# Weights and operands moved by TensorE start 192 instead of 64 bytes past a multiple of 256

## The chip, the core and the metric

The kernel runs on one core of a Trainium2 chip. The metric is device time in microseconds (us), taken as the median of the runs shown. One further execution was profiled; rows of the trace come from that one. A partition is one of the 128 rows of the on-chip memory SBUF; "byte k of a tile" below always means byte k of the tile's stretch within a partition.

## What is computed

Two transformer blocks follow one another on 256 tokens of width 2048, all in float32. Cut to the products that matter here:

```
y = rmsnorm(x) @ w_in                       # 2048 x 7472, feeds the delta-rule and the RWKV mixers
h = x + mixers(y) @ w_out                   # 2048 x 2048
h = h + attention(rmsnorm(h) @ wq, mem @ wk, mem @ wv) @ wo
h = h + square(relu(rmsnorm(h) @ w_up)) @ w_down   # 2048 x 8192 and back
x = rmsnorm(h)
o = two_attentions(x @ w_in_2) @ w_out_2    # 2048 x 8192, 2048 x 2048
out = layer_norm(alpha * x + o)
```

## The kernel before, in words

All the large products are cut into 91 blocks of up to 512 weight columns (`BLOCKS`, from `block_table`). A block's weights arrive by DMA in slots of 4 x 128 rows (`weights_raw`, four slots, `sync_stream`). ScalarE copies them, half a slot at a time, into a rounded "head" (`scalar_split`, L688), and VectorE subtracts to get the "rest" (`vector_split`, L695). Each product is then the sum of three matmuls in the type fp32r: head by head, head by rest, rest by head (`tensor_block`, L734 and L737).

A matmul on TensorE has two inputs from SBUF. One is *loaded*: 128 columns are put into the array by a weight load. The other *moves*: its columns are streamed over what is loaded. Every matmul here has a weight load of its own, and the load for the next matmul runs while the one before streams.

There are two kinds of blocks:

- *Flipped* blocks (`flip=True`, L734): the weights are loaded, 128 columns of them, and 256 columns (tokens) of the operand move. These are all of `w_in`, `xattn_wk`, `xattn_wq`, `mlp_w_up` and six of every eight blocks of `w_in_2`.
- The others (L737): 128 tokens of the operand are loaded, and 512 weight columns move. These are `xattn_wv`, `w_out`, `xattn_wo`, `mlp_w_down`, two of every eight blocks of `w_in_2` (columns 4 and 5), and `w_out_2`.

Where things lie is written out by hand in `Program.tiles`. `Room.take(..., past=k)` moves a tile's start up to k bytes past a multiple of 256. The weight tiles and the two operand tiles are taken at a multiple of 256 with 16 elements (64 bytes) to spare. Each can so be used in two places: from element 0, or from element 16. `self.operand` is the operand pair seen from element 0, `self.moved` the same memory seen from element 16. `weights_on(b)` says from which element a block's weights lie in their tiles: 16 where the operand loaded is `self.moved` (the four blocks of `xattn_wv` and four of `w_in_2`), 0 everywhere else. The second operand pair (`self.second`, for `xattn_wq` and `mlp_w_up`) starts 64 bytes past a multiple of 256.

So before the change, in flipped blocks the loaded weights start at a multiple of 256 and the moving operand 64 bytes past one. In the other blocks both start at a multiple of 256, or both 64 bytes past one.

TensorE, ScalarE, VectorE and GpSimd each follow an order written out by hand (`ORDER`), in which the blocks' steps alternate with the small steps of the mixers and of the attentions. They meet through semaphores: `head_made`, `rest_made`, `used` (a half's matmuls are done, so its tiles are free) and `bank_read`.

Of the kernel before, what the change touches and what calls it, by code (L numbers as in the profile page):

```python
# [9 lines left out]
F32R = mybir.dt.float32r  # L10
# [5 lines left out]
P = 128  # L16
D = 2048
T = 256
NT = T // P
KT = D // P  # L20
SLOT_K = 4
COLS = 512
HALF_K, SLOTS, RING = 2, 4, 4
# [99 lines left out]
def block_table():  # L123
    out = []

    def add(weights, col, flip, row=0, cols=COLS, halves=8, kt=0, hidden=False):
        half = out[-1].half + out[-1].halves if out else 0
        out.append(Block(weights, col, row, cols, halves, kt, flip, hidden, half))

    add("w_in", LORA_COL, True, cols=3 * P)  # L130
    for part, c in IN_ORDER:
        add("w_in", c * COLS + (GDN_COLS if part == "rw" else 0), True)
    for c in range(4):
        add("xattn_wk", c * COLS, True)
    for c in range(4):
        add("xattn_wv", c * COLS, False)
    for c in range(4):
        add("w_out", c * COLS, False)
    for c in range(4):
        add("xattn_wq", c * COLS, True)  # L140
    for c in range(4):
        add("xattn_wo", c * COLS, False)
    for quarter in range(4):
        for c in range(4):
            add("mlp_w_up", quarter * D + c * COLS, True)
        for c in range(4):
            add("mlp_w_down", c * COLS, False, row=quarter * D, hidden=True)
    for part in range(2):
        for c in IN2_ORDER:
            add("w_in_2", (8 * part + c) * COLS, c not in (4, 5))  # L150
    for row, halves in ((0, 6), (12 * P, 2)):
        for c in range(4):
            add("w_out_2", c * COLS, False, row=row, halves=halves, kt=row // P)
    return out


BLOCKS = block_table()
# [170 lines left out]
class Room:  # L328
# [5 lines left out]
    def take(self, name, *shape, dt=F32, past=None):  # L334

        if past is not None:
            self.at += (past - self.at) % 256
        size = math.prod(shape[1:]) * (2 if dt == BF16 else 4)
        tile = self.nc.alloc_sbuf_tensor_at(name, list(shape), dt, offset=self.at)
        self.at = (self.at + size + 31) // 32 * 32  # L340
        self.top = max(self.top, self.at)
        return tile
# [26 lines left out]
class Program:  # L369
# [21 lines left out]
    def tiles(self, room):  # L391
        take = room.take

        at = room.at
        raw = [take(f"weights_raw{j}", P, SLOT_K * COLS + 16, past=0) for j in range(SLOTS)]
        room.at = at
        rest = [take(f"weights_rest{j}", P, SLOT_K * COLS + 16, dt=F32R, past=0) for j in range(SLOTS)]
        head = [take(f"weights_head{k}", P, HALF_K * COLS + 16, dt=F32R, past=0) for k in range(RING)]  # L400
        both = [take("operand_" + x, P, KT * T + 16, dt=F32R, past=0) for x in ("head", "rest")]
        place = lambda x, on, n: x[:, on:on + x.shape[1] - 16].rearrange("p (k n) -> p k n", n=n)
        self.raw, self.rest, self.head = ({on: [place(x, on, COLS) for x in tiles] for on in (0, 16)}
                                          for tiles in (raw, rest, head))
        self.operand, self.moved = ([place(x, on, T) for x in both] for on in (0, 16))
        self.cst = take("constants", P, N_CONST)
        self.par, self.mix_gain = take("parameters", P, 2 * P), take("norm_mix_columns", P, KT)
        self.junk = take("junk", P, D, dt=BF16)
        self.ss, self.rstd = take("square_sums", P, 4), take("rstd", P, 4)
        self.minus_half = take("minus_half", P, 16)  # L410
        self.diag = take("diagonals", P, NT, P)

        self.ln_scale = take("ln_scale", P, NT, 4, 32)
        self.sq_parts, self.norm_scale, self.rstd_wide = take("square_parts", P, NT, 4), take("norm_scales", P, 2, NT), take("rstd_wide", P, T)
        self.a_dt = take("a_log_dt_bias", P, 2, GDN_H)
        base = room.at

        self.lora = take("lora", P, 3, T)
        self.rbuf = take("rwkv_rkv", P, 24, T)
        silu = room.at  # L420
        self.before = [take(f"before_silu{g}", P, 2, T) for g in range(2)]
        self.y_out = [take(f"silu_out{c}", P, T) for c in range(4)]

        room.at = silu
        self.mem_part = [take(f"mem_quarter{k}", P, NT, COLS) for k in range(2)]
        self.filt, self.half_tanh = take("filtered", P, T), take("half_tanh", P, T)
        self.filt_w = take("filter_taps", P, 4, 4)
        mixing = room.at

        self.x_nat = take("x", P, NT, D)  # L430
        self.rows, self.mix_rows = take("parameter_rows", P, 2, P), take("norm_mix_rows", KT, P)
        self.t5, self.dil = take("t5_bias", 32, AH), take("dilated", 32, 4 * T)
        self.t5_tab = take("t5_table", AH, 2 * T)
        self.rpb, self.na_tab = take("rpb", AH, 7, 31), take("na_table", AH, 7, P)
        room.at = mixing
        self.mem_nat = take("mem", P, NT, D)

        room.at = mixing
        self.gdn_tiles(lambda name, *shape: take("gdn_" + name, P, *shape))
        self.rw_tiles(room, lambda name, *shape: take("rw_" + name, P, *shape))  # L440

        room.at = base
        self.h = take("h", P, NT, D)
        later = room.at

        self.second = (take("second_operand_head", P, KT, T, dt=F32R, past=64),
                       take("second_operand_rest", P, KT, T, dt=F32R, past=64))
        behind = room.at
        self.xk, self.xv, self.qh = take("xa_k_T", P, KT, T), take("xa_v", P, NT, D), take("xa_head_q_T", P, XD // P, T)
        self.e, self.e_T = take("xa_weights", P, NT, T), take("xa_weights_T", P, NT, T)  # L450
        self.mx, self.den = take("xa_max", P, NT), take("xa_sum", P, NT)

        room.at = behind
        self.relu = [take(f"mlp_relu{g}", P, 2, T) for g in range(2)]
        self.hid = [take("mlp_hidden_" + x, P, KT, T, dt=F32R, past=0) for x in ("head", "rest")]

        self.fin_gain = take("norm_final_rows", P, D)

        self.ln_gain, self.ln_rows = take("ln_gain_rows", P, D), take("ln_bias_and_gain", P, D)
        self.ln_stats, self.ln_mean_var = take("ln_stats", P, NT, D // COLS, 6), take("ln_mean_var", P, NT, 2)  # L460
        self.ln_scale_T = take("ln_scale_T", P, T)

        room.at = later
        half_w = AH * AD
        self.part = [dict(qk=take(f"att_qk_T_{n}", P, 16, T), v=take(f"att_v_{n}", P, NT, half_w),
                          g=take(f"att_gate_T_{n}", P, 8, T)) for n in "ab"]
        self.g_tanh = take("att_gate_tanh", P, 2, T)
        stats = [[take(f"att_{name}{k}", P, 2, NT) for name in ("max", "sum")] for k in range(2)]
        wide = lambda x: x.rearrange("p (a i) t -> p a i t", a=2)
        k_a = self.part[0]["qk"][:, 8:16, :]  # L470
        ps = self.ps

        self.sets = [(take("att_scores", P, 2, NT, T), take("att_weights_T", P, 2, NT, T), *stats[0],
                      [ps[k] for k in (2, 3, 2, 3, 4)]),
                     (wide(k_a[:, 0:4, :]), wide(k_a[:, 4:8, :]), *stats[1], [ps[k] for k in (5, 6, 5, 6, 7)])]
        assert room.top <= self.nc.sbuf_usable_end, room.top
# [55 lines left out]
    def semaphores(self):  # L532
# [90 lines left out]
                      for n, mask in (("dilated", (("add0",), ("add1",))), ("near0", (("add0", "mask0"), ("add1", "mask1"))),  # L623
                                      ("near1", (("add0", "mask0"), ("add1", "mask1"))))]

        tiles = lambda x, c: [f"{x}{c}{i}" for i in range(NT)]
        self.l_pool = marks("last_norm_gpsimd", "var", "rstd")
        self.l_dve = marks("last_norm_vector", *(x for c in range(4) for x in tiles("stat", c) + (tiles("gain", c) if c < 3 else [])),
                           "mean0", "mean1", *tiles("gain", 3), "scale",
                           *(f"y{c}{i}" for i in range(NT) for c in range(4)))  # L630
        self.l_pe = marks("last_norm_tensor", "turned", *(f"shift{c}{i}" for i in range(NT) for c in range(4)))
# [64 lines left out]

    def weights_on(self, b):

        return 0 if BLOCKS[b].flip or BLOCKS[b].hidden or self.operand_of(b) is not self.moved else 16

    def operand_of(self, b):
        if BLOCKS[b].hidden:
# [1961 lines left out]
```

How the kernel before makes its waits and increments, by code:

```python
    def sync_stream(self, first, last):  # L645
        sp = self.sp
        for l in range(first, last):
            yield l
            block, slot = BLOCKS[OF_HALF[2 * l]], l % SLOTS
            raw = self.raw[self.weights_on(OF_HALF[2 * l])][slot]
            part = 2 * l - block.half
            first = block.row + part * HALF_K * P
            rows = slice(first, first + SLOT_K * P)
            w = self.w[block.weights]
            if l >= SLOTS:
                sp.wait_ge(self.used, 2 * (l - SLOTS) + 2)
            if TABLES_FROM <= l < TABLES_FROM + 2 * AH and l % 2 == 0:
                self.sync_table((l - TABLES_FROM) // 2)
            if block.cols == COLS:
# [19 lines left out]
    def scalar_split(self, n):  # L679
        if n >= HALVES:
            return
        raw, head, _ = self.half_tiles(n)
        if n % 2 == 0:
            self.act.wait_ge(self.weights_arrived[n // 2 % SLOTS].sem, 16 * (n // 2 // SLOTS) + 32)
        if n >= RING:
            self.act.wait_ge(self.used, n - RING + 1)
        self.act.activation(head, raw, ACT.Copy).then_inc(self.head_made, 1)
# [1 line left out]
    def vector_split(self, n):  # L690
        if n >= HALVES:
            return
        raw, head, rest = self.half_tiles(n)
        self.dve.wait_ge(self.head_made, n + 1)
        self.dve.tensor_tensor(rest, raw, head.bitcast(F32), ALU.subtract).then_inc(self.rest_made, 1)
# [77 lines left out]
        def keep(g):  # L773
            self.act.wait_ge(*self.block_made(b, g))
            if wait:
                self.act.wait_ge(*wait(g))
            dst = to(g)
```

## Time and profile before

| | |
|---|---|
| median of 3 runs | 2378.31 us (2378.04 to 2379.12) |
| the profiled execution | 2377.69 us |
| its span, first to last instruction | 2376.4 us |
| mean granted clock of TensorE | 0.998 |
| TensorE matmul busy | 2338.5 us (98% of the span) |
| TensorE weight load busy | 2104.9 us (89%) |
| VectorE / ScalarE / GpSimd busy | 58% / 45% / 7% |
| DMA | 414.78 MB, mean 175 GB/s |

A matmul's own duration is no measure of pace, because matmuls overlap: the next starts long before the one before has drained. The pace is the distance from one matmul's start to the next one's. It is read by counting starts in a stretch of the trace.

### The profile page before, as it was taken

What the parts mean: (1) busy time and instruction counts of PE and PEld (TensorE: products, weight loads), DVE (VectorE), ACT (ScalarE), POOL (GpSimd) and SP (SyncE); (2) the same over time, 40 slices, a digit from 0 to 9 for tenths busy, and PEclk for the clock granted to TensorE, in tenths of its full rate; (3) what the DMA queues carried; (4) which work ended last, traced back from release to release, by engine and by line L of the source; (5) the groups of instructions that cost most, each with busy time, mean ns of one, the idle gap of its engine ahead of it and who ended that gap; (6) DMA issues with size and microseconds to landing.
All of it is one profiled execution on the core that took longest, in us unless ns stands there. A gap on an engine that the chain in (4) does not pass through costs nothing.

```text
span 2376.4 us, 42745 instructions
## 1 busy us (share of the span) xinstructions
PE 2338.5 (98%) x18613; PEld 2104.9 (89%) x18613; DVE 1373.3 (58%) x1986; ACT 1064.9 (45%) x1648; POOL 159.6 (7%) x199
## 2 busy tenths in 40 slices
PE   7999999999999999999999999999999999999998
PEld 7999999988887788998998998998997999989986
DVE  5478675665566455445545445445455556657676
ACT  5445444444443344344443443443444445445452
POOL 0010212211221000000010000000000000000000
PEclk9999999999999999999999999999999999999999
DMA  6545444524443486435655555565555555565653
GB/s 243 179 146 183 141 148 158 169 92 133 140 134 121 146 282 204 158 125 189 220 184 193 191 189 192 187 194 192 183 194 177 186 183 189 179 201 174 181 181 124
DMA packets 233399, 414.78 MB, mean 175 GB/s; under 512 B 28449, under 2 KB 49588, under 8 KB 232052
## 3 DMA queue, kind: packets, MB, share of 16 engines
q1 hardware_dynamic: 213900, 385.39, 50.6%
q10 hardware_dynamic: 19312, 26.65, 3.3%
q8 instruction: 146, 2.39, 0.4%
q14 instruction: 41, 0.34, 0.0%
HBM read 401.43 MB, written 18.44 MB: 177 GB/s over the span
## 4 chain that ended last, share of the span: by engine, by line
PE 95%; DVE 3%; ACT 1%; issue 1%; DMA 0%; POOL 0%; SPq 0%; ACTq 0%; DVEq 0%; POOLq 0%
PE bank L734 48%; PE bank L737 32%; PE bank L1578 1%; PE bank L1588 1%; PE bank L1585 1%; PE bank L2014 1%; DVE weights_rest L695 1%; PE bank L2030 1%; ACT weights_head L688 1%; PE bank L1905 1%; PE bank L2022 1%; PE bank L1921 1%; PE bank L1289 1%; PE bank L1283 1%; PE bank L1561 1%
## 5 line engine op out<-in xcount | busy, mean ns | idle before, releaser
L695 DVE TENSOR_TENSOR weights_rest<-weights_raw,weights_head 128x1024 fp32r<-128x1024 f32 (+1 forms) x696 | 848.3, 1225 | 694.5 <-ACT weights_head L688 693.6
L688 ACT ACTIVATE weights_head<-weights_raw 128x1024 fp32r<-128x1024 f32 (+1 forms) x696 | 735.2, 1057 | 1017.7 <-PE bank L734 541.7
L734 PE MATMUL bank<-operand_head,weights_head 128*128 128x256 f32 x1968 | 578.5, 294 | 4.1 <-DVE weights_rest L695 2.2
L734 PE MATMUL bank<-operand_head,weights_rest 128*128 128x256 f32 x1968 | 548.8, 279 | 0.0
L734 PE MATMUL bank<-operand_rest,weights_head 128*128 128x256 f32 x1968 | 548.7, 279 | 0.0
L734 PEld LDWEIGHTS bank<-operand_head,weights_head 128*128 128x128 f32 x1968 | 369.2, 188 | 26.0 <-issue 10.7
L734 PEld LDWEIGHTS bank<-operand_rest,weights_head 128*128 128x128 f32 x1968 | 369.7, 188 | 0.5
L734 PEld LDWEIGHTS bank<-operand_head,weights_rest 128*128 128x128 f32 x1968 | 369.5, 188 | 0.0
L734 PE MATMUL bank<-second_operand_head,weights_head 128*128 128x256 f32 x1280 | 359.7, 281 | 0.0
L734 PE MATMUL bank<-second_operand_rest,weights_head 128*128 128x256 f32 x1280 | 357.5, 279 | 0.0
L734 PE MATMUL bank<-second_operand_head,weights_rest 128*128 128x256 f32 x1280 | 357.1, 279 | 0.0
L737 PE MATMUL bank<-weights_head,operand_head 128*128 128x512 f32 x640 | 256.2, 400 | 1.2 <-DVE h L796 0.6
L737 PE MATMUL bank<-weights_head,operand_rest 128*128 128x512 f32 x640 | 249.7, 390 | 0.0
L737 PE MATMUL bank<-weights_rest,operand_head 128*128 128x512 f32 x640 | 249.6, 390 | 0.0
L734 PEld LDWEIGHTS bank<-second_operand_head,weights_head 128*128 128x128 f32 x1280 | 240.4, 188 | 0.6
L734 PEld LDWEIGHTS bank<-second_operand_head,weights_rest 128*128 128x128 f32 x1280 | 240.3, 188 | 0.0
L734 PEld LDWEIGHTS bank<-second_operand_rest,weights_head 128*128 128x128 f32 x1280 | 239.7, 187 | 0.4
L737 PE MATMUL bank<-weights_head,mlp_hidden_head 128*128 128x512 f32 x512 | 199.6, 390 | 0.0
L737 PE MATMUL bank<-weights_head,mlp_hidden_rest 128*128 128x512 f32 x512 | 199.3, 389 | 0.0
L737 PE MATMUL bank<-weights_rest,mlp_hidden_head 128*128 128x512 f32 x512 | 199.2, 389 | 0.0
L737 PEld LDWEIGHTS bank<-weights_head,operand_head 128*128 128x128 f32 x640 | 120.1, 188 | 30.5 <-issue 3.2
L737 PEld LDWEIGHTS bank<-weights_head,operand_rest 128*128 128x128 f32 x640 | 120.1, 188 | 25.7
(393 smaller groups left out, 2351.2 us busy)
## 6 DMA issues: line engine op xcount, KB each, us to landing
weights_raw<-in_w_in_dram SPq DMA_DIRECT2D x120, 1024.0 KB, 5.2
weights_raw<-in_mlp_w_up_dram SPq DMA_DIRECT2D x64, 1024.0 KB, 5.1
weights_raw<-in_mlp_w_down_dram SPq DMA_DIRECT2D x64, 1024.0 KB, 5.0
weights_raw<-in_w_out_dram SPq DMA_DIRECT2D x32, 1024.0 KB, 5.1
weights_raw<-in_xattn_wk_dram SPq DMA_DIRECT2D x16, 1024.0 KB, 6.2
weights_raw<-in_xattn_wv_dram SPq DMA_DIRECT2D x16, 1024.0 KB, 5.5
weights_raw<-in_xattn_wq_dram SPq DMA_DIRECT2D x16, 1024.0 KB, 5.0
weights_raw<-in_xattn_wo_dram SPq DMA_DIRECT2D x16, 1024.0 KB, 5.0
```

The source lines that it names most:

```text
L688: self.act.activation(head, raw, ACT.Copy).then_inc(self.head_made, 1)
L695: self.dve.tensor_tensor(rest, raw, head.bitcast(F32), ALU.subtract).then_inc(self.rest_made, 1)
L734: m = pe.matmul(bank[:, o:o + T], w[:, k, c * P:(c + 1) * P], x[:, kt, :], **kw)
L737: m = pe.matmul(bank[:, :], x[:, kt, g * P:(g + 1) * P], w[:, k, :], **kw)
L1283: m = pe.matmul(b1[r, i * C:(i + 1) * C], self.level[l % 2][r, i, :], self.xq[r, 0, i, :], start=True, stop=True)
L1289: pe.matmul(b2[r, i * C:(i + 1) * C], self.xq[r, 1, i, :], self.yy[r, i, :], start=True, stop=True)
L1561: m = pe.matmul(bank[halves[s], (2 * i + kind) * P:(2 * i + kind + 1) * P], x[c, cols], ar[c, i, :, halves[s]], start=True, stop=True)
L1578: m = pe.matmul(bx[r, n * C:(n + 1) * C], self.lvr[l % 2][r, n, :], self.xr[r, n, :], start=True, stop=True)
L1585: pe.matmul(by[r, n * C:(n + 1) * C], self.qr[r, n, :], self.yr[r, n, :], start=True, stop=True)
L1588: m = pe.matmul(by[r, (4 + n) * C:(5 + n) * C], self.yr[r, n, :], self.qr[r, n, :], start=True, stop=True)
L1905: m = pe.matmul(b0[:, i * T:(i + 1) * T], self.qh[:, c, i * P:(i + 1) * P], self.xk[:, n * (XD // P) + c, :], start=c == 0, stop=c == XD / ...
L1921: m = pe.matmul((b2, b3)[c // 2][:, (c % 2) * T:(c % 2 + 1) * T], self.xv[:, k, at:at + P], self.e_T[:, k, :], start=k == 0, stop=k == NT - 1)
```

## The change

Every place where a moving operand began at element 16 (64 bytes) of its tile becomes element 48 (192 bytes): the second view of weights and operands, the room kept for it, `weights_on`, and the start of the second operand pair. Nothing else is edited: no instruction is added, removed or reordered.

```diff
-        raw = [take(f"weights_raw{j}", P, SLOT_K * COLS + 16, past=0) for j in range(SLOTS)]
+        raw = [take(f"weights_raw{j}", P, SLOT_K * COLS + 48, past=0) for j in range(SLOTS)]
         room.at = at
-        rest = [take(f"weights_rest{j}", P, SLOT_K * COLS + 16, dt=F32R, past=0) for j in range(SLOTS)]
-        head = [take(f"weights_head{k}", P, HALF_K * COLS + 16, dt=F32R, past=0) for k in range(RING)]
-        both = [take("operand_" + x, P, KT * T + 16, dt=F32R, past=0) for x in ("head", "rest")]
-        place = lambda x, on, n: x[:, on:on + x.shape[1] - 16].rearrange("p (k n) -> p k n", n=n)
-        self.raw, self.rest, self.head = ({on: [place(x, on, COLS) for x in tiles] for on in (0, 16)}
+        rest = [take(f"weights_rest{j}", P, SLOT_K * COLS + 48, dt=F32R, past=0) for j in range(SLOTS)]
+        head = [take(f"weights_head{k}", P, HALF_K * COLS + 48, dt=F32R, past=0) for k in range(RING)]
+        both = [take("operand_" + x, P, KT * T + 48, dt=F32R, past=0) for x in ("head", "rest")]
+        place = lambda x, on, n: x[:, on:on + x.shape[1] - 48].rearrange("p (k n) -> p k n", n=n)
+        self.raw, self.rest, self.head = ({on: [place(x, on, COLS) for x in tiles] for on in (0, 48)}
                                           for tiles in (raw, rest, head))
-        self.operand, self.moved = ([place(x, on, T) for x in both] for on in (0, 16))
+        self.operand, self.moved = ([place(x, on, T) for x in both] for on in (0, 48))
...
-        self.second = (take("second_operand_head", P, KT, T, dt=F32R, past=64),
-                       take("second_operand_rest", P, KT, T, dt=F32R, past=64))
+        self.second = (take("second_operand_head", P, KT, T, dt=F32R, past=192),
+                       take("second_operand_rest", P, KT, T, dt=F32R, past=192))
...
-        return 0 if BLOCKS[b].flip or BLOCKS[b].hidden or self.operand_of(b) is not self.moved else 16
+        return 0 if BLOCKS[b].flip or BLOCKS[b].hidden or self.operand_of(b) is not self.moved else 48
```

## Rows read from the trace of the kernel before

**Rows 1.** The page's part 1: busy time, share of the span, instructions.

```profile
PE 2338.5 (98%) x18613; PEld 2104.9 (89%) x18613; DVE 1373.3 (58%) x1986; ACT 1064.9 (45%) x1648; POOL 159.6 (7%) x199
```

**Rows 2.** The page's part 4: the chain that ended last, by engine and line.

```profile
PE 95%; DVE 3%; ACT 1%; issue 1%; DMA 0%; POOL 0%; SPq 0%; ACTq 0%; DVEq 0%; POOLq 0%
PE bank L734 48%; PE bank L737 32%; PE bank L1578 1%; PE bank L1588 1%; PE bank L1585 1%; PE bank L2014 1%; DVE weights_rest L695 1%; PE bank L2030 1%; ACT weights_head L688 1%; PE bank L1905 1%; PE bank L2022 1%; PE bank L1921 1%; PE bank L1289 1%; PE bank L1283 1%; PE bank L1561 1%
```

**Rows 3.** The page's part 5, TensorE: count | busy us, mean ns | idle before.

```profile
L734 PE MATMUL bank<-operand_head,weights_head 128*128 128x256 f32 x1968 | 578.5, 294 | 4.1 <-DVE weights_rest L695 2.2
...
L734 PE MATMUL bank<-second_operand_head,weights_head 128*128 128x256 f32 x1280 | 359.7, 281 | 0.0
...
L737 PE MATMUL bank<-weights_head,operand_head 128*128 128x512 f32 x640 | 256.2, 400 | 1.2 <-DVE h L796 0.6
...
L737 PE MATMUL bank<-weights_head,mlp_hidden_head 128*128 128x512 f32 x512 | 199.6, 390 | 0.0
```

**Rows 4.** Windows, line L734: stretch, us, matmuls busy (count), loads, clock, DMA share, GB/s.

```profile
1163.00:1164.00 1.00, 1.00 (x11) 1.00 (x10) 1.00 1.02 385
1163.00:1205.00 42.00, 42.00 (x359) 42.00 (x358) 1.00 0.60 193
```

**Rows 5.** The same view, line L734, three earlier and later stretches.

```profile
190.00:191.00 1.00, 1.00 (x11) 1.00 (x10) 1.00 0.11 36
190.00:203.00 13.00, 13.00 (x117) 13.00 (x116) 1.00 0.64 192
...
2139.00:2140.00 1.00, 1.00 (x11) 1.00 (x10) 1.00 0.17 61
2139.00:2144.00 5.00, 5.00 (x47) 5.00 (x46) 1.00 0.08 22
```

**Rows 6.** Timeline: start us, duration us, engine, line, operation; after a mixer's step.

```profile
609.26 0.39 PE L734 MATMUL bank<-operand_head,weights_head 128*128 128x256 f32 x1
609.37 0.19 PEld L734 LDWEIGHTS bank<-operand_rest,weights_head 128*128 128x128 f32 x1
609.49 0.28 PE L734 MATMUL bank<-operand_rest,weights_head 128*128 128x256 f32 x1
...
609.60 0.28 PE L734 MATMUL bank<-operand_head,weights_rest 128*128 128x256 f32 x1
```

**Rows 7.** Windows, line L737: first pair of `w_in_2`, second of `mlp_w_down`.

```profile
1909.00:1910.00 1.00, 1.00 (x6) 0.84 (x5) 1.00 0.99 270
1909.00:1927.00 18.00, 18.00 (x81) 14.92 (x80) 1.00 0.65 206
...
1257.00:1258.00 1.00, 1.00 (x7) 0.81 (x6) 1.00 0.65 188
1257.00:1275.00 18.00, 18.00 (x82) 14.88 (x81) 1.00 0.60 201
```

**Rows 8.** Timeline of TensorE in `xattn_wv`, between two steps of a mixer.

```profile
788.72 0.39 PE L737 MATMUL bank<-weights_rest,operand_head 128*128 128x512 f32 x1
...
789.65 0.40 PE L737 MATMUL bank<-weights_head,operand_rest 128*128 128x512 f32 x1
```

**Rows 9.** Waits: engine, line, waited for: us in total, times, longest.

```profile
ACT weights_head L688 <- PE bank L734: 541.7, 329, 5.3
...
ACT weights_head L688 <- PE bank L737: 441.8, 270, 5.1
```

**Rows 10.** The page's part 6: DMA issues, count, KB each, median us to landing.

```profile
weights_raw<-in_w_out_dram SPq DMA_DIRECT2D x32, 1024.0 KB, 5.1
weights_raw<-in_xattn_wk_dram SPq DMA_DIRECT2D x16, 1024.0 KB, 6.2
weights_raw<-in_xattn_wv_dram SPq DMA_DIRECT2D x16, 1024.0 KB, 5.5
```

**Rows 11.** Groups by line, ScalarE, in 1909 to 1924, then in 1257 to 1272.

```profile
L688 ACT ACTIVATE weights_head<-weights_raw 128x1024 fp32r<-128x1024 f32 x6 | 6.4, 1061 | 10.0 <-PE bank L737 10.0
...
L688 ACT ACTIVATE weights_head<-weights_raw 128x1024 fp32r<-128x1024 f32 x5 | 5.3, 1061 | 8.4 <-PE bank L737 8.4
```

## The prediction, made before the changed kernel ran

> **What bounds the kernel now.** First the busy times: TensorE is busy 98% of the span, and no other engine more than 58% [rows 1]. Next the chain that ended last: 95% of it is TensorE, 48% of the span on L734 alone (flipped blocks) and 32% on L737 (the others) [rows 2]. So the end is set by how fast one matmul starts after another. In the groups of TensorE the idle time before these lines is a few us in all [rows 3], so nothing outside TensorE holds them up. L734 has 3 x 1,968 + 3 x 1,280 = 9,744 matmuls; L737 has 3 x 640 + 3 x 512 = 3,456 [rows 3].
>
> The pace comes from the windows. Two windows with the same start are subtracted, so that the matmuls cut by the first edge fall out. In `mlp_w_up` 359 - 11 = 348 starts fall in 41 us: 117.8 ns a matmul [rows 4]. In a block of `w_in`, 117 - 11 = 106 starts fall in 12 us: 113.2 ns; in one of `w_in_2`, 36 in 4 us, 111 ns with a count's uncertainty of 3 [rows 5]. The granted clock is 1.00 (2.4 GHz) in all of them. That is the point of this case: the same instruction, with its operands in the same places modulo 256, has **two settled paces**, 4.6 ns apart. A stretch keeps its pace from one half to the next. Differences of start times over the timeline show the slow one for some 8,500 flips and the fast one for some 600; the other 600 stand next to another line's step ([rows 6] is one of these).
>
> What sets the slow pace? After a mixer's step a weight load started at 609.37, 0.11 us after its predecessor's matmul, so it had little company; the matmul that needed it started at 609.49 [rows 6]. A load with little beside it so takes 0.12 us (0.11 to 0.13 by the rounding) from its start to its matmul, which is the whole of the slow pace. The flips look bound by their loads, and the loads' addresses don't change.
>
> **The change part by part.** It adds and removes no instruction. The sum is made against the profiled execution, 2377.69 us (span 2376.4), which lies 0.6 us under the median of the runs, 2378.31.
>
> (1) *Flips, 9,744 matmuls.* The moving operand goes from 64 to 192 bytes past 256; the loaded weights stay at 0. No row shows a flip at another distance, so the cost per matmul is bounded by nearby rows. Downwards: all of them at the fast pace, -4.6 ns. Upwards: one more step of the same size, +4.6 ns. Between them I take the middle, no change at the slow pace, because it equals a load with little beside it [rows 4, 6], and that can't depend on where the operand lies. [...] If the 600 lose it: 600 x 4.6 ns = +2.8 us. I take half, **+1.4 us**.
>
> The Trainium skill ("TensorE: Matmul & The Clock Gate", section "Step-by-step: what each phase is for") says that TensorE has two independent read ports, one for each operand, so that a load takes nothing from a running matmul. By it the place is indifferent and the time stays at 2377.7; two paces for one placing [rows 4, 5] show that something besides the operands' lengths counts, so I don't lean on it. The same page ("Back-to-back issue gap") gives 256/2.4 + 2.5 = 109.2 ns; neither pace reaches that, and with all flips there the time would be about 2302, an estimate from that page that nothing here supports.
>
> (2) *Blocks whose operand is `self.moved` and loaded: 4 of `xattn_wv`, 4 of `w_in_2`.* They are 8 x 8 x 2 x 2 x 3 = 768 matmuls of 512 columns. Both inputs move on by 128 bytes, their distance stays 0. In `w_in_2` (both at 64) 81 - 6 = 75 start in 17 us; in `mlp_w_down` (both at 0) 82 - 7 = 75 in 17 us [rows 7]: 226.7 ns either way. So **0**. The bound above is an unsettled stretch: four starts from 788.72 to 789.65, 232.5 ns [rows 8], so 768 x 5.8 ns = 4.5 us. Below I allow the same.
>
> (3) *What fills those tiles.* The slots of these eight blocks are written 192 bytes past by 8 x 4 = 32 DMAs on SP's queue. Landing takes 5.5 us at 64 (`xattn_wv`), against 5.1 and 6.2 at 0 [rows 10], so the place doesn't show. Cover: ScalarE's split waits for TensorE to free a head tile, 541.7 + 441.8 us in all [rows 9], with slots loaded ahead. Without that cover 32 x 0.4 us = 13 us would be at stake. Splits take 1,061 ns at 64 and at 0 alike [rows 11]. **0**.
>
> (4) *Everything placed behind.* The padded sizes round up to the same multiples of 256 (8,256 and 8,384 bytes both to 8,448; 4,160 and 4,288 to 4,352; the first operand tile 16,448 and 16,576 to 16,640), so weights and operands start where they did. Only what follows, from the constants to the tiles ahead of `mlp_hidden`, moves on by 128 bytes, all together, so distances among these tiles hold. The small matmuls number 18,613 - 9,744 - 3,456 = 5,413 [rows 1, 3]. I take **0**; with one step of 4.6 ns each, 25 us either way would be the far bound.
>
> Sum: 2377.7 + 1.4 = 2379.1 for an execution like the profiled one, and 2379.7 for the median.
>
> **The rivals.** *A. The fast pace takes over.* If at 192 the two streams fall in step wherever they start, 8,500 flips gain 4.6 ns: -39 us, **2339**. For it: the fast pace is a state that lasts [rows 5], so it needs only to be reached; a different distance changes which starting moments lead to it. Against it: at 64 it is reached rarely, and a load alone takes 0.12 us [rows 6].
>
> *B. The streams collide more (slower).* The walk of the moving operand over 1,024 bytes and that of the load over 512 may get in each other's way at 192 more often than at 64. The price is one more step on the 8,500 and two on the 600: 39 + 5.5 = 44.6 us, **2423**. For it: L737 shows that unsettled stretches lie 5.8 ns above settled ones [rows 7, 8]. Against it: the slow pace already equals a load with little beside it. It decides from the point where a flip's walk lasts longer than the 117.8 ns that its load needs; below that, extra collisions are hidden.
>
> *C. The distance does nothing.* Loads bind at both and the fast stretches come as often as now: **2378.3**. It lies within my forecast's own range and is counted there.
>
> **How the numbers follow.** A measurement of this kernel tells about 0.2% (4.8 us) from no change. My forecast with C has 0.40, its own range 2374 to 2384. Rival A or a part of it has 0.30, rival B or a part of it 0.30. Neither can be left out with 2 in 10, so the range runs from A to B: 2338 to 2424. The parts (2) to (4) fit inside that.
>
> **What would show it.** Right: the windows of `mlp_w_up` still count about 348 starts in 41 us, those of L737 75 in 17 us, and the fast stretches of `w_in` are shorter or gone. A: 362 starts in those 41 us. B: 335. Part (2) fails if `w_in_2`'s 512-column blocks leave 226.7 ns; part (3) if ScalarE's split begins to wait for DMA; part (4) if the mixers' lines grow in the chain. The prediction is wrong if the flips' pace is set not by the load but by how the two streams meet: then 117.8 ns is as much a matter of the 64 bytes as 113.2 is.

## The result, and the profile after

The changed kernel takes **2364.07 us** (median of 4 executions, 2362.80 to 2366.84) against 2378.72 us of the kernel before in the same comparison: a ratio of 0.9939, interval 0.9925 to 0.9953, 14.6 us less. The forecast was 2379.7, so the likeliest case failed; the time lies between it and rival A. The profiled execution has a span of 2363.1 us, 13.3 us under that of before.

The page's part 1 and part 4 (chain that ended last, by engine and by line), kernel after:

```profile
PE 2324.4 (98%) x18613; PEld 2091.3 (88%) x18613; DVE 1372.3 (58%) x1986; ACT 1065.1 (45%) x1648; POOL 159.7 (7%) x199
...
PE 94%; DVE 3%; ACT 2%; issue 1%; DMA 0%; POOL 0%; ACTq 0%; SPq 0%; DVEq 0%; POOLq 0%
PE bank L734 47%; PE bank L737 32%; PE bank L1578 1%; DVE weights_rest L695 1%; PE bank L1588 1%; PE bank L1585 1%; ACT weights_head L688 1%; PE bank L2014 1%; PE bank L2030 1%; PE bank L1905 1%; PE bank L2022 1%; PE bank L1921 1%; PE bank L1289 1%; PE bank L1283 1%; PE bank L877 0%
```

TensorE's busy time fell by 14.1 us and L734 went from 48 to 47% of the chain; L737 stayed at 32%, and VectorE, ScalarE and GpSimd are as busy as before [rows 1, 2]. So the gain lies in the flips, the matmuls of the flipped blocks (L734). Which flips, the windows say (line L734: stretch, us, matmuls busy (count), loads, clock, DMA share, GB/s). First a stretch of `w_in` in the kernel before, which was not among the rows ahead:

```profile
97.00:98.00 1.00, 1.00 (x11) 1.00 (x10) 1.00 0.22 84
97.00:112.00 15.00, 15.00 (x130) 15.00 (x129) 1.00 0.49 151
```

Then the kernel after: the same stretch, and two stretches of `mlp_w_up`:

```profile
97.00:98.00 1.00, 1.00 (x11) 1.00 (x11) 1.00 0.00 0
97.00:112.00 15.00, 15.00 (x134) 15.00 (x134) 1.00 0.58 191
...
1163.00:1164.00 1.00, 1.00 (x11) 1.00 (x11) 1.00 0.00 0
1163.00:1205.00 42.00, 42.00 (x359) 42.00 (x359) 1.00 0.56 178
1335.00:1336.00 1.00, 1.00 (x11) 1.00 (x10) 1.00 0.00 0
1335.00:1376.00 41.00, 41.00 (x351) 41.00 (x350) 1.00 0.56 180
```

In `w_in` 119 starts in 14 us (117.6 ns) became 123 (113.8 ns): the slow pace became the fast one. In `mlp_w_up` there are still 359 - 11 = 348 starts in 41 us, exactly as before [rows 4], and 340 in the 40 us of the later stretch (339 before). The granted clock is 1.00 throughout, so it has no part in this.

The differences of start times of all flips give the account. Between 112 and 115 ns (fast) there were 607 and are now 3,989; between 116 and 122 ns (slow) there were 8,537 and are now 5,034. 3,382 flips x 4.4 ns (the two groups' means, 117.8 less 113.4) = 14.9 us. The sums of the differences between neighbouring flips, by weights: `w_in` 335.8 to 330.1 us, `w_in_2` 270.0 to 264.2, `xattn_wq` 90.9 to 89.2, `xattn_wk` 88.8 to 87.8, `mlp_w_up` 361.3 to 361.3. Together that is -14.2 us; the other start differences changed by +0.8. The sum, -13.4 us, stands against -13.3 of the span.

The rest stayed. Windows of L737 (after: `mlp_w_down`, then the blocks of `w_in_2` that lie at 192) answer to [rows 7]:

```profile
1257.00:1258.00 1.00, 1.00 (x6) 0.84 (x5) 1.00 0.50 193
1257.00:1275.00 18.00, 18.00 (x81) 14.92 (x80) 1.00 0.55 186
2000.00:2001.00 1.00, 1.00 (x6) 0.83 (x5) 1.00 0.62 115
2000.00:2018.00 18.00, 18.00 (x81) 14.91 (x80) 1.00 0.61 192
```

75 starts in 17 us in both, 226.7 ns as before. The splits' waits (engine, line, waited for: us in total, times, longest) and the landing of the weights (the page's part 6), kernel after:

```profile
ACT weights_head L688 <- PE bank L734: 530.9, 328, 5.3
ACT weights_head L688 <- PE bank L737: 441.8, 270, 5.1
```

```profile
weights_raw<-in_w_out_dram SPq DMA_DIRECT2D x32, 1024.0 KB, 5.0
...
weights_raw<-in_xattn_wv_dram SPq DMA_DIRECT2D x16, 1024.0 KB, 5.2
```

ScalarE's split still waits above all for TensorE [rows 9]; its waits for the weights' DMAs sum to 19.3 us, against 17.6 before. The DMAs that now write at 192 (`xattn_wv`) land in 5.2 us, against 5.5 at 64 before; those of `w_out`, at 0, in 5.0 [rows 10].

### The profile page after: what moved, and what is told of

Read it like the earlier page. It is cut to its first block, busy times and chain, and to the rows that moved or that the text cites. A ratio compares the mean times of both kernels' runs of the same rounds, so it can differ in the third digit from the quotient of the medians.

```text
span 2363.1 us, 42745 instructions
## 1 busy us (share of the span) xinstructions
PE 2324.4 (98%) x18613; PEld 2091.3 (88%) x18613; DVE 1372.3 (58%) x1986; ACT 1065.1 (45%) x1648; POOL 159.7 (7%) x199
## 4 chain that ended last, share of the span: by engine, by line
PE 94%; DVE 3%; ACT 2%; issue 1%; DMA 0%; POOL 0%; ACTq 0%; SPq 0%; DVEq 0%; POOLq 0%
PE bank L734 47%; PE bank L737 32%; PE bank L1578 1%; DVE weights_rest L695 1%; PE bank L1588 1%; PE bank L1585 1%; ACT weights_head L688 1%; PE bank L2014 1%; PE bank L2030 1%; PE bank L1905 1%; PE bank L2022 1%; PE bank L1921 1%; PE bank L1289 1%; PE bank L1283 1%; PE bank L877 0%
## 5 line engine op out<-in xcount | busy, mean ns | idle before, releaser
L734 PE MATMUL bank<-operand_head,weights_head 128*128 128x256 f32 x1968 | 575.5, 292 | 4.4 <-DVE weights_rest L695 2.4
L734 PE MATMUL bank<-operand_rest,weights_head 128*128 128x256 f32 x1968 | 547.2, 278 | 0.0
L734 PE MATMUL bank<-operand_head,weights_rest 128*128 128x256 f32 x1968 | 546.6, 278 | 0.0
L734 PEld LDWEIGHTS bank<-operand_head,weights_head 128*128 128x128 f32 x1968 | 370.6, 188 | 26.4 <-issue 10.7
L734 PEld LDWEIGHTS bank<-operand_rest,weights_head 128*128 128x128 f32 x1968 | 370.5, 188 | 0.5
L734 PEld LDWEIGHTS bank<-operand_head,weights_rest 128*128 128x128 f32 x1968 | 370.0, 188 | 0.0
L734 PE MATMUL bank<-second_operand_head,weights_head 128*128 128x256 f32 x1280 | 360.7, 282 | 0.0
L734 PE MATMUL bank<-second_operand_rest,weights_head 128*128 128x256 f32 x1280 | 359.0, 280 | 0.0
L734 PE MATMUL bank<-second_operand_head,weights_rest 128*128 128x256 f32 x1280 | 359.0, 280 | 0.0
L737 PE MATMUL bank<-weights_head,operand_head 128*128 128x512 f32 x640 | 256.2, 400 | 1.2 <-DVE h L796 0.6
L737 PE MATMUL bank<-weights_head,operand_rest 128*128 128x512 f32 x640 | 249.7, 390 | 0.0
L737 PE MATMUL bank<-weights_rest,operand_head 128*128 128x512 f32 x640 | 249.6, 390 | 0.0
L734 PEld LDWEIGHTS bank<-second_operand_head,weights_rest 128*128 128x128 f32 x1280 | 245.0, 191 | 0.0
L734 PEld LDWEIGHTS bank<-second_operand_head,weights_head 128*128 128x128 f32 x1280 | 240.5, 188 | 0.6
L734 PEld LDWEIGHTS bank<-second_operand_rest,weights_head 128*128 128x128 f32 x1280 | 240.3, 188 | 0.3
L737 PE MATMUL bank<-weights_head,mlp_hidden_head 128*128 128x512 f32 x512 | 199.5, 390 | 0.0
L737 PE MATMUL bank<-weights_head,mlp_hidden_rest 128*128 128x512 f32 x512 | 199.2, 389 | 0.0
L737 PE MATMUL bank<-weights_rest,mlp_hidden_head 128*128 128x512 f32 x512 | 199.2, 389 | 0.0
L737 PEld LDWEIGHTS bank<-weights_head,operand_head 128*128 128x128 f32 x640 | 120.1, 188 | 30.5 <-issue 3.2
L737 PEld LDWEIGHTS bank<-weights_head,operand_rest 128*128 128x128 f32 x640 | 120.1, 188 | 25.7
```

The source lines that it names most:

```text
L734: m = pe.matmul(bank[:, o:o + T], w[:, k, c * P:(c + 1) * P], x[:, kt, :], **kw)
L737: m = pe.matmul(bank[:, :], x[:, kt, g * P:(g + 1) * P], w[:, k, :], **kw)
```

## The experiments

"Distance" below means: place of the moving operand less place of the loaded one, modulo 256 bytes. In the flips it was 64 before and is 192 after. The expectations name theories by letters: **M**, the pace belongs to the moving stream and its place only chooses between two paces; **M2**, the moving operand's place alone decides; **D, D2**, the distance decides; **S**, the second operand pair makes the gain; **E**, the way in decides which pace a stretch takes; **O**, `mlp_w_up` has something of its own; **B**, a load has a time of its own below the paces seen. "Before" below is the kernel before in the same comparison. In windows two stretches with the same start are subtracted, as above; fences of windows have the columns named above.

### Which of the two edits makes the gain

`operand_only`: the first pair and the weights that move over it at 192, the second pair left at 64.

```diff
-        self.second = (take("second_operand_head", P, KT, T, dt=F32R, past=192),
-                       take("second_operand_rest", P, KT, T, dt=F32R, past=192))
+        self.second = (take("second_operand_head", P, KT, T, dt=F32R, past=64),
+                       take("second_operand_rest", P, KT, T, dt=F32R, past=64))
```

> Only the first operand pair and the weights that move over it go to 192; the second pair stays at 64. Theory M (the pace of a flip belongs to the moving stream, and the place decides which of the two paces a stretch falls into): the gain is made block by block, so the gains of w_in, xattn_wk and w_in_2 stay (5.7 + 1.0 + 5.8 us by sums of start distances before and after) and that of xattn_wq goes: about 2366. Rival S (the second pair's place, or the shift of the tiles behind it, makes the gain): about 2378.

Measured: 2365.96 us, ratio 0.9947 (0.9931 to 0.9964).

`second_only`: the kernel before with the last two lines of the diff above at 192.

> Only the second operand pair (xattn_wq, mlp_w_up) goes to 192. Theory M: xattn_wq alone gains, 1.7 us: about 2377, and mlp_w_up keeps 348 starts in 41 us. Rival S: about 2364.

Measured: 2377.36 us, ratio 0.9992 (0.9982 to 1.0001); `mlp_w_up` counts 340 starts in 40 us. M's sums hold to a microsecond, S falls: nearly all of the gain is made by the blocks that move the first pair, and what lies behind the second pair is indifferent. One thing M didn't foresee: in `operand_only` `xattn_wq` too is 0.9 us shorter (90.9 to 90.0), with its operand still at 64.

### Other distances: 0 and 128

```diff
...
-        self.operand, self.moved = ([place(x, on, T) for x in both] for on in (0, 16))
+        self.operand, self.moved = ([place(x, on, T) for x in both] for on in (0, 32))
...
```

`all_at_128` is the change with 32 elements (128 bytes) in each place of it, `all_at_0` the same with 0.

> Everything that was moved to 192 lies at 128 in place of it. Theory M: both paces exist here too, 113.3 and 117.8 ns and no third one; how often each is entered is not foretold, so 2339 to 2382. Rival D (the distance between the loaded and the moving stream sets the pace by how often they meet): at 128, half of 256, a pace that neither 64 nor 192 shows, or one pace throughout.

> Nothing is moved past a multiple of 256: loaded and moving operand both begin at 0. Theory M: again only the paces 113.3 and 117.8 ns in flips, 226.7 ns in the other blocks, time 2339 to 2382. Rival D: loaded and moving streams in step with each other meet most here, so a pace above 117.8 ns; with one more step of 4.6 ns on the flips, above 2420.

Measured: 2392.89 us at 128, ratio 1.0064 (1.0049 to 1.0079); 2399.17 us at 0, ratio 1.0088 (1.0073 to 1.0103). Windows of `mlp_w_up`, `all_at_128`:

```profile
1335.00:1336.00 1.00, 1.00 (x11) 1.00 (x10) 1.00 0.88 291
1335.00:1376.00 41.00, 41.00 (x344) 41.00 (x343) 1.00 0.57 185
```

and `all_at_0`:

```profile
1335.00:1336.00 1.00, 1.00 (x11) 1.00 (x10) 1.00 1.03 403
1335.00:1376.00 41.00, 41.00 (x344) 41.00 (x343) 1.00 0.59 187
```

333 starts in 40 us in both, 120.1 ns. The start differences in `mlp_w_up` show how: at 0 there is one pace, 120 ns, in 3,053 of 3,067; at 128 they run through values from 115 to 123. So there are more than two paces, and M falls in that form. D is right in kind, but not with its size at 0: 21 us were lost, not the 42 and more that it named.

### Is it the distance, or the place of the moving operand?

Both runs load the flips' weights at 128 in place of 0. `loads128_moving64` is the kernel before with that; its distance is that of the changed kernel. `loads128_moving192` is the changed kernel with that; its distance is that of the kernel before.

```diff
...
-        return 0 if BLOCKS[b].flip or BLOCKS[b].hidden or self.operand_of(b) is not self.moved else 16
+        return 32 if BLOCKS[b].flip else 0 if BLOCKS[b].hidden or self.operand_of(b) is not self.moved else 16
```

> The flips' loaded weights go from 0 to 128; the moving operand stays at 64. The distance from load to moving operand is that of the changed kernel (192 modulo 256), the place of the moving operand that of the kernel before. Theory D2 (the distance decides which pace is entered): like the changed kernel, about 2364, fast pace in some 40% of the flips. Theory M2 (the place of the moving operand alone decides): like before, about 2378, fast pace in 6%. Either way mlp_w_up at 117.8 ns.

> Loads at 128 and moving operand at 192: the distance of the kernel before (64), the place of the changed kernel. D2: like before, about 2378. M2: like the changed kernel, about 2364.

Measured: 2365.73 us, ratio 0.9941 (0.9926 to 0.9955), and 2379.04 us, ratio 0.9999 (0.9990 to 1.0009). Windows of `w_in` and `mlp_w_up` in `loads128_moving64`:

```profile
97.00:98.00 1.00, 1.00 (x12) 1.00 (x11) 1.00 0.00 0
97.00:112.00 15.00, 15.00 (x135) 15.00 (x134) 1.00 0.52 166
...
1163.00:1164.00 1.00, 1.00 (x11) 1.00 (x10) 1.00 1.04 408
1163.00:1205.00 42.00, 42.00 (x373) 42.00 (x372) 1.00 0.59 192
```

and of `w_in` in `loads128_moving192`:

```profile
97.00:98.00 1.00, 1.00 (x11) 1.00 (x10) 1.00 0.94 365
97.00:112.00 15.00, 15.00 (x130) 15.00 (x129) 1.00 0.50 166
```

These two runs decide. With not one moving operand shifted, loads alone moved by 128 bytes bring the whole gain (123 starts in 14 us, as after); with the moving operand at 192 and the loads moved too, nothing is gained (119, as before). D2 holds, M2 falls: between these places the distance counts, and neither place by itself. The tiles that are loaded are also written 128 bytes further on in both runs, by DMA, ScalarE and VectorE; the changed kernel gains the same without that, and `loads128_moving192` gains nothing with it, so it isn't the cause. And 64 less 128 acts like 192, while 64 and 192 differ: so far as these places go, the distance counts modulo 256 and not modulo 128.

The last two rows of the first fence show more: 362 starts in 41 us, so here the first group of `mlp_w_up` (its first four blocks of 16) ran at the fast pace, which it had neither before nor after. Its later groups kept 117.8 ns. The expectation had 117.8 for all of them.

### Is the slow pace the time of a load?

Three runs of the kernel before with less work in each flip; the first matmul into a bank stays whole. `move224` and `move192` leave out the last 32 or 64 tokens of the products, `load64` half of their rows. The first diff is that of `move224` (`move192` has 64 in place of 32), the second that of `load64`; the line added makes the flips' line L735.

```diff
-                        m = pe.matmul(bank[:, o:o + T], w[:, k, c * P:(c + 1) * P], x[:, kt, :], **kw)
+                        e = T if kw["start"] or (half, k, a) == (0, 0, 0) else T - 32
+                        m = pe.matmul(bank[:, o:o + e], w[:, k, c * P:(c + 1) * P], x[:, kt, 0:e], **kw)
```

```diff
-                        m = pe.matmul(bank[:, o:o + T], w[:, k, c * P:(c + 1) * P], x[:, kt, :], **kw)
+                        e = P if kw["start"] or (half, k, a) == (0, 0, 0) else P // 2
+                        m = pe.matmul(bank[0:e, o:o + T], w[:, k, c * P:c * P + e], x[:, kt, :], **kw)
```

> Of the kernel before; flips move 224 columns in place of 256, except the first matmul of each bank (the last 32 tokens of the flipped products are left out). Theory M (the moving stream sets the slow pace): the pace falls by about 32 columns x 0.44 ns = 14 ns, to 99 to 104 ns: 2230 to 2250. The prediction's step (the slow pace is the time of a load): still 117.8 ns in mlp_w_up and about 2378.

> Of the kernel before; flips load 64 weight columns in place of 128, except for the first matmul of each bank (half of the rows of the flipped products are left out); all 256 columns of the operand still move. Theory M: still 117.8 ns in mlp_w_up, about 2378. The prediction's step (loads bind): the load takes less, so the pace falls to 113.3 ns or below, 2340 or less.

> Of the kernel before; flips move 192 columns in place of 256, except the first matmul of each bank (the last 64 tokens of the flipped products are left out). With 224 columns the settled starts lay 109 ns apart at the least, where 32 columns less than 256 at 0.44 ns each would give 99. Theory B (a load has a time of its own, about 109 ns, and binds below that): 109 ns again, about 2290 to 2330. Rival: the columns count on, 85 to 95 ns, 2100 to 2200.

Measured, one execution each: 2328.32 us (`move224`), 2364.46 (`load64`) and 2324.05 (`move192`), beside 2379.44 (first two) and 2378.81 of before. Windows of `mlp_w_up`, `move224`:

```profile
1335.00:1336.00 1.00, 1.00 (x11) 1.00 (x11) 1.00 0.91 268
1335.00:1376.00 41.00, 41.00 (x369) 41.00 (x369) 1.00 0.63 204
```

`move192`:

```profile
1335.00:1336.00 1.00, 1.00 (x11) 1.00 (x11) 1.00 0.07 29
1335.00:1376.00 41.00, 41.00 (x369) 41.00 (x368) 1.00 0.58 188
```

`load64`:

```profile
1335.00:1336.00 1.00, 1.00 (x11) 1.00 (x10) 1.00 0.36 66
1335.00:1376.00 41.00, 41.00 (x354) 41.00 (x353) 1.00 0.58 186
```

With the same loads of 128 columns the starts lie 40/358 = 111.7 ns apart in `move224` and `move192`, so a load doesn't need 117.8 ns: the prediction's step is refuted, and neither its 2378 us nor M's 2230 to 2250 came. M's 99 to 104 ns don't come either: 64 columns less bring no more than 32 less. (These are means: 64 of the 3,067 start differences of `mlp_w_up` in `move192` are 89 to 91 ns.) Something that doesn't depend on the moving columns holds the mean at some 112 ns, just under the fast pace. The load is the candidate (theory B, whose 109 ns was a little low); a fixed time per matmul isn't excluded, since no run shortened both. Half a load alone gives 40/343 = 116.6 ns: neither the 117.8 of M nor the 113.3 or less of the prediction's step. Why it is a little under the slow pace is open.

### Finer distances

`at_224_and_160`: first pair at 224, second at 160 (56 elements, `past=160`). `at_160_and_224`: exchanged. `at_96_and_32`: first pair at 96, second at 32.

> The first operand pair at 224, the second at 160, loads at 0. Theory D (the distance from load to moving operand, modulo 256, decides; 0 gave 120.0 ns throughout, 64 mostly 117.8, 128 a mixture of 115 to 122, 192 mostly 113.3): what lies between two tried distances takes the paces of one of them, so w_in and w_in_2 at 224 show 113.3 or 120 ns, and mlp_w_up at 160 shows 113.3 or 115 to 122: together 2340 to 2400. Theory M2 in its last form (the fast pace is the property of one place only): 224 and 160 are both above 117 ns and the time is over 2378.

> The two distances exchanged: first pair at 160, second at 224. Theory D: the paces that the two distances show in the run at_224_and_160 go with the distance to the other blocks: mlp_w_up gets what w_in_2 had there, within 1 ns, unless the way in from mlp_w_down decides. If the way in decides, mlp_w_up keeps 117.8 ns in both runs.

> First pair at 96, second at 32. Theory D: between the paces at 64 and 128 for w_in and w_in_2 (117.8 to 120), between those at 0 and 64 for mlp_w_up (117.8 to 120): 2378 to 2400, no faster than before.

Measured: 2387.22, ratio 1.0034 (1.0021 to 1.0047); 2384.58, ratio 1.0024 (1.0015 to 1.0033); 2387.65, ratio 1.0036 (1.0024 to 1.0049). Windows of `mlp_w_up` at distance 32 (`at_96_and_32`):

```profile
1335.00:1336.00 1.00, 1.00 (x11) 1.00 (x10) 1.00 0.82 193
1335.00:1376.00 41.00, 41.00 (x354) 41.00 (x353) 1.00 0.60 191
```

Mean time from start to start over all of `mlp_w_up`, by the distance of the operands in bytes:

| distance | 0 | 32 | 64 | 128 | 160 | 192 | 224 |
|---|---|---|---|---|---|---|---|
| ns | 120.0 | 117.0 | 117.8 | 119.7 | 118.7 | 117.8 | 118.4 |

In these means 64 and 192 don't differ, because `mlp_w_up` kept the slow pace at both; the next section takes that up. The intermediate distances have paces of their own (mixtures of 115 to 125 ns), so the expectation that each would take over a neighbour's was wrong for 224; 160 does show a mixture like that of 128. Lasting stretches at 113.3 ns were seen at 64 and 192 alone. Distance 32 gives `mlp_w_up` 117.0, a little under the 117.8 to 120 expected. Distance 96 is as slow as 0, and not between 64 and 128 as expected: `w_in` and `w_in_2` sum to 343.3 and 275.3 us there, against 343.0 and 275.2 at 0 and 339.4 and 273.1 at 128. The exchange of 160 and 224 came out as theory D has it: leaving out differences over 130 ns, next to another step, `w_in_2` and `mlp_w_up` have means of 118.3 and 118.3 ns at 224, and of 118.0 and 118.6 at 160, within the 1 ns allowed.

### Why `mlp_w_up` kept the slow pace

`mlp_w_up` runs in four groups of four blocks. The last three of them follow `mlp_w_down` with no other step between. These runs are the changed kernel with the weights of `mlp_w_down` at 64, 128 or 192 (16, 32 or 48 elements).

```diff
-        return 0 if BLOCKS[b].flip or BLOCKS[b].hidden or self.operand_of(b) is not self.moved else 48
+        return 48 if BLOCKS[b].hidden else 0 if BLOCKS[b].flip or self.operand_of(b) is not self.moved else 48
```

> The changed kernel, with the weights of mlp_w_down (they move) at 64 in place of 0; its loaded operand stays at 0. Three of the four groups of mlp_w_up (2,304 flips) follow mlp_w_down. Theory E (a stretch keeps the pace into which its first matmuls fall, and the way in decides): with another step ahead of them these groups are drawn anew; if they fall into the fast pace 362 starts fall in 41 us, and 2,304 x 4.44 ns = 10 us go: about 2354. If they fall into the slow one again, 2364. Rival O (mlp_w_up is slow by something of its own): 117.8 ns and 2364 in all three runs of this kind. The pace of mlp_w_down itself: 226.7 ns, as in all blocks of 512 columns so far.

> As down_at_64, with the weights of mlp_w_down at 128. Theory E: 2354 or 2364, and over the three runs both should be seen. Rival O: 2364.

> As down_at_64, with the weights of mlp_w_down at 192, the place of the operand that moves in mlp_w_up. Theory E: 2354 or 2364. Rival O: 2364.

Measured: 2367.55, ratio 0.9953 (0.9938 to 0.9967); 2366.01, ratio 0.9961 (0.9945 to 0.9977); 2364.37, ratio 0.9954 (0.9938 to 0.9970). Windows in `down_at_192`, `mlp_w_up` (L734), then `mlp_w_down` (L737):

```profile
1335.00:1336.00 1.00, 1.00 (x11) 1.00 (x11) 1.00 0.00 0
1335.00:1376.00 41.00, 41.00 (x364) 41.00 (x364) 1.00 0.58 186
...
1430.00:1431.00 1.00, 1.00 (x6) 0.82 (x5) 1.00 0.74 100
1430.00:1460.00 30.00, 30.00 (x130) 24.20 (x129) 1.00 0.58 192
```

353 starts in 40 us: `mlp_w_up` runs at 113.3 ns, block after block, with its own operands where the change put them. O falls, and E holds in so far as what runs ahead can change the pace that a stretch takes. But `mlp_w_down` went to 29 us / 124 = 233.9 ns, from 226.6 (29/128 in both kernels). By sums of start differences `mlp_w_up` gave 12.9 us back and `mlp_w_down` took 10.1. The expectation had taken `mlp_w_down` at 226.7 for granted; that was the miss. At 64 and 128 it slowed as well (229.1 and 232.5 ns on average) and the three groups behind it stayed slow in the execution profiled. For `down_at_128` that execution is the slowest of its ten (2377.59 us; six lie from 2361.8 to 2366.4, the other three from 2373.4 to 2375.8), so its trace doesn't tell what the faster ones did. The ten times of `down_at_192` fall into 2362.3 to 2365.2 and 2374.9 to 2375.7, and the profiled one is among the lower. In both runs the two groups' means lie 11 to 12 us apart, about what `mlp_w_up`'s pace is worth, but no run has a profile on both sides of it, so that is a guess. If it holds, one and the same way in can lead to either pace.

The last three put the loaded operand of `mlp_w_down` at the same place as its weights, distance 0:

```diff
-        self.hid = [take("mlp_hidden_" + x, P, KT, T, dt=F32R, past=0) for x in ("head", "rest")]
+        self.hid = [take("mlp_hidden_" + x, P, KT, T, dt=F32R, past=192) for x in ("head", "rest")]
...
```

> The changed kernel with mlp_w_down's weights and its loaded operand (the pair mlp_hidden) both at 192. Theory D (distance decides the pace): mlp_w_down is back at 226.9 ns, since the distance is 0 as in w_in_2 (both at 192, 227.0 ns). Theory E (the way in decides the pace of mlp_w_up): the step ahead of it moves from 192 like its own, so it is drawn as in down_at_192: fast, 113.3 ns. Both together: 2364 - 13 = 2351. If only D holds and the fast way in needed the unsettled mlp_w_down: 2364. If only E holds: 2361.

> The same with both streams of mlp_w_down at 64. Theory D: 226.9 ns. Theory E: mlp_w_up fast or slow throughout its last three groups, 2354 or 2364; which, is not foretold.

> The same with both streams of mlp_w_down at 128. Theory D: 226.9 ns. Theory E: 2354 or 2364; which, is not foretold.

Measured: 2364.02, ratio 0.9937 (0.9920 to 0.9954); 2365.87, ratio 0.9940 (0.9925 to 0.9955); 2361.52, ratio 0.9929 (0.9914 to 0.9944). Windows in `down_both_at_192`, first and second group of `mlp_w_up`, then `mlp_w_down`:

```profile
1163.00:1164.00 1.00, 1.00 (x11) 1.00 (x10) 1.00 0.00 0
1163.00:1200.00 37.00, 37.00 (x329) 37.00 (x328) 1.00 0.61 193
1335.00:1336.00 1.00, 1.00 (x11) 1.00 (x10) 1.00 0.94 305
1335.00:1376.00 41.00, 41.00 (x351) 41.00 (x350) 1.00 0.60 192
...
1430.00:1431.00 1.00, 1.00 (x6) 0.84 (x5) 1.00 1.00 365
1430.00:1460.00 30.00, 30.00 (x134) 24.86 (x133) 1.00 0.62 208
```

`mlp_w_down` is back at 29/128 = 226.6 ns: D holds for it too. The three groups of `mlp_w_up` that follow it are slow in all three runs, as before and after: a `mlp_w_down` settled at 226.7 ns leads into the slow pace from every place tried. So the 2351 of the expectation didn't come, but its second case, 2364 with only D holding.

The first group of `mlp_w_up` is fast in the stretch shown (318 in 36 us, 113.2 ns) and in `down_both_at_128`, slow in `down_both_at_64`. It begins behind `xattn_wo`, with 48 flips at the slow pace; then come eight small matmuls of a norm (L877) and the rest of the group. What parts the runs shows in the timeline of TensorE in `down_both_at_192`: a short stop near the 144th flip, where two starts come 0.15 and 0.20 us after the one before in place of 0.12.

```profile
1152.10 0.28 PE L734 MATMUL bank<-second_operand_rest,weights_head 128*128 128x256 f32 x1
1152.21 0.28 PE L734 MATMUL bank<-second_operand_head,weights_rest 128*128 128x256 f32 x1
1152.36 0.36 PE L734 MATMUL bank<-second_operand_head,weights_head 128*128 128x256 f32 x1
1152.56 0.28 PE L734 MATMUL bank<-second_operand_rest,weights_head 128*128 128x256 f32 x1
```

Ahead of it the starts lie 118 ns apart, behind it 113. Of the nine runs with `mlp_w_up` at distance 192, five have such a stop there and are fast behind it (`loads128_moving64` already ahead of it); the four without it, the changed kernel among them, stay slow. In the two runs with the stop and distance 64 the group stays slow. This holds more widely. In the twelve runs whose flips lie at 64 or 192 and are left whole there are 1,219 stretches of 16 flips and more with no start difference over 130 ns, and none of them has five differences in a row at the one pace and five at the other. So a pace lasts until TensorE is interrupted, and is taken anew behind that; at 192 it is more often the fast one.

`down_both_at_128` is 2.6 us under the changed kernel, the worth of that first group, but the intervals overlap: not shown to be faster.

## Why the prediction was wrong, point by point

**Part (1), the flips, failed.** The step was: "The flips look bound by their loads, and the loads' addresses don't change." It took the slow pace for the time of a load, from one load that took 0.12 us from its start to its matmul [rows 6]. That number is a latency and not a rate, and the rows don't show the load alone: the matmul before it is listed until 609.65. About the same latency stands at the head of the fast stretch of [rows 5], in the kernel before:

```profile
188.20 0.19 PEld L734 LDWEIGHTS bank<-operand_rest,weights_head 128*128 128x128 f32 x1
188.31 0.28 PE L734 MATMUL bank<-operand_rest,weights_head 128*128 128x256 f32 x1
```

It is 0.115 us by the start times, and the flips behind it run 113.2 ns apart. So this latency doesn't tell the paces apart, and the fast pace itself, with the same loads of 128 columns, shows that a load doesn't need 117.8 ns. `move224` and `move192` run such loads 111.7 ns apart. In the load's place the runs put the distance between the two operands, which decides how often the fast pace is taken: by 6% of the flips at 64, by 41% at 192, and at 0 there is a slower pace of 120.0 ns in place of both. From the step followed "no change at the slow pace", where 3,503 flips left it. The +1.4 us, half of a loss of the 600 fast flips, no run shows: at 192 the fast flips rose from 607 to 3,989.

Two of the three signs named for a right prediction came all the same, 348 starts in 41 us in `mlp_w_up` and 75 in 17 us in L737. That was luck as far as the first goes: `mlp_w_up` stayed slow because its way in led into the slow pace and nothing moved it out again, not because a load bound it. The third sign failed: the fast stretches of `w_in` grew. The prediction's last sentence named what would make it wrong, that the pace is set "by how the two streams meet", and `loads128_moving64` bears that out: shifting the loads alone gives the gain.

The prediction had seen two paces for one placing [rows 4, 5]. The Trainium skill ("TensorE: Matmul & The Clock Gate", section "Step-by-step: what each phase is for") says that the loads have a read port of their own and take nothing from the running matmul. The runs disagree: loads moved by 128 bytes changed the time by 0.6%, and at distance 0 the flips of `mlp_w_up` start 120.0 ns apart, against 113.3 at best. That the prediction didn't lean on the Trainium skill here was right; that it leaned on the single load instead was not.

**Part (2) was right.** The blocks of 512 columns whose inputs both move keep distance 0 and 226.7 ns; `xattn_wv` sums to 83.8 us before and after. `down_at_192` shows what kept it right: with a distance of 192 such blocks slow to 233.9 ns.

**Parts (3) and (4) were right.** ScalarE's split waits 1.7 us more for DMA in all (17.6 to 19.3), and the matmuls outside L734 and L737 sum to 357.4 us before and 358.0 after, far inside the 25 us allowed. `second_only`, which shifts what lies behind the second pair, is no slower than before (ratio 0.9992).

**Rival A was right in mechanism and too large.** It said that "the fast pace is a state that lasts [rows 5], so it needs only to be reached; a different distance changes which starting moments lead to it". That is what happened. It had 8,500 flips gain; 3,382 did. What was left out is the way in: 2,304 flips of `mlp_w_up` come straight from `mlp_w_down` and enter the slow pace at both distances; its first group came in slow too and, in the changed kernel, meets no stop near its 144th flip; in `w_in`, `w_in_2`, `xattn_wk` and `xattn_wq` part of the stretches still fall into the slow one. The 362 starts that rival A named appear in `loads128_moving64`, with the distance of 192.

**Rival B** didn't happen at 192, but slower distances exist: at 0 and 128 the flips of `mlp_w_up` start 120.0 and 119.7 ns apart, and the kernels lose 21 and 15 us. That the streams collide there isn't shown. Its price of 4.6 ns a flip was twice what 0 shows (120.0 - 117.8 = 2.2 ns). **Rival C** fell: the distance matters.

## What to carry to other kernels

Where TensorE is the bound and each matmul has a load of its own, read the pace from start to start, block by block, and look for two values of it: a kernel with two paces for one instruction may gain from where its operands lie. Try the distance between loaded and moving operand modulo 256 bytes, for each shape by itself: here flips of 256 columns did best at 192 and worst at 0 and 96, blocks of 512 columns best at 0. And don't take a latency for a rate: to say that a load binds, shorten what runs beside it and see whether the pace stays. Look also at what interrupts a stretch: here a pace lasted until the next interruption.

## What was not expected of the hardware

- Distance 192 and distance 64 share the same two paces, 113.3 and 117.8 ns; what differs is how often the fast one is entered (some 40% and 6% of the flips). Once entered, a pace lasted through 768 matmuls (`mlp_w_up` in both kernels), and it changed only behind an interruption of TensorE.
- A load shifted by 128 bytes is worth as much as a moving operand shifted by 128 bytes: 2365.73 and 2364.07 us.
- Moving fewer columns didn't bring the mean of the flips below some 112 ns: 224 and 192 columns both give 358 starts in 40 us. The Trainium skill ("TensorE: Matmul & The Clock Gate", section "LDWEIGHTS (loading the stationary operand)") gives a load columns/1.2 ns; for 128 columns that is an estimate of 106.7 ns, which would fit a bound by the load with 5 ns on top. No run here shows a load's time by itself: the trace lists 0.19 us for one [rows 6], longer than the pace.
- Open: what in the chip makes the distance count, why a settled `mlp_w_down` always leads into the slow pace, which pace an interruption leads to, and whether the 112 ns are the load's.
